# A mixture-of-experts decoder step: four 32-row tiles to a step instead of two 64-row tiles

## The chip, the cores and the metric

The kernel runs on one core of a Trainium2 chip. The metric is device time in microseconds (us) of one execution. Inside the core, PE (TensorE) multiplies matrices, DVE (VectorE) and ACT (ScalarE) copy and compute, POOL (GpSimd) issues gathers and scatters, and SP (SyncE) does nothing but wait and issue transfers. Each of them runs its own program in order, and they meet at semaphores.

## The reference

One step of a two-layer decoder over 592 rows of 1024 channels (16 meta tokens, 512 prompt tokens, 64 sample tokens). Each layer is a token mixer, a layer norm, a mixture of experts and another layer norm. What the change touches is the mixture:

```python
gl = x @ rg_w + rg_b                       # 4 groups, the best one is taken
sel = expert logits of that group          # 8 experts, the best two are taken
hid = silu(x @ w_gate[e]) * (x @ w_up[e])  # 1024 -> 256, per chosen expert e
out = sum over the two e of gate_e * (hid @ w_down[e])   # 256 -> 1024
```

There are 32 experts a layer, with 3 MB of fp32 weights each (1 MB gate, 1 MB up, 1 MB down), and 1184 pairs of a row and an expert. Worked out from the reference's inputs, the rows of experts 0 to 31 are, in layer 0: 53 32 38 22 37 29 30 35 31 33 37 30 32 28 38 25 18 16 17 23 19 24 13 20 61 58 50 58 56 81 79 61; in layer 1: 53 10 35 32 36 28 17 19 15 43 64 5 21 14 54 10 44 15 7 146 78 50 118 192 7 8 1 7 24 5 4 22. No expert is empty, so all 192 MB of weights are read.

## The kernel before

**Tiles and steps.** Each expert's rows are padded to tiles of R = 64 rows, laid out one expert after the other. Two consecutive tiles make one step ("duo") of 128 rows. Layer 0 has 34 tiles, so 17 steps; layer 1 has 38, so 19. On PE, the first tile of a step computes in columns 0 to 63 of the array and the second in columns 64 to 127, with different weights.

**One step, on PE** (`experts`, L1292): `gate_up` (L1304) multiplies by gate and up in NCH = 4 chunks; `turn_x` (L1296) transposes the next step's rows; `turn_hid` (L1335) transposes the hidden rows; `down` (L1319) multiplies by the down weights in FK = 2 chunks. ACT computes the silu (L724) and copies the transposed rows (L704). DVE multiplies (`multiply`, L1777), copies the turned hidden rows (`copy_hidT`, L1781) and the result (`copy_y`, L1771). POOL gathers the rows of step s+2 (`load_x`) and scatters the results of step s (`store_y`).

**The weights** come into a ring of SLOTS = 5 slots of 3 MB, one expert a slot. SP loads expert r into slot r % 5 (`load_expert`, L498): three transfers of 1 MB, on one queue. Before it issues them it waits until expert r-2 has landed, tells the others so (`weights_ready`), and waits until expert r-5, the slot's last owner, has been **copied** out of the slot: `wait_gate_up_copied` and `wait_down_copied` (L515, L519). The first five experts of a layer are loaded ahead, while the mixer and the router still run.

**The copies.** PE never reads the ring. DVE copies gate and up of both tiles of a step into `w_gu` (`copy_gu`, L1758, lines 1764 and 1765: eight copies a step, while the step before is still being multiplied), ACT copies down into `w_dn` (`copy_dn`, L707, four copies a step). `gu_ready` and `dn_ready` count the copied chunks, `gu_used` and `dn_used` the chunks that PE is done with. A slot is thus free as soon as the copies are made, which can be a whole step before the products are.

Of the kernel before, what the change touches and what calls it, by code (L numbers as in the profile page):

```python
# [5 lines left out]
ALU = mybir.AluOpType  # L6
# [4 lines left out]
U32 = mybir.dt.uint32  # L11
# [3 lines left out]
P = 128  # L15
# [5 lines left out]
def build_decoder_step(nc, x_prompt, x_sample, state_a, state_b, meta, sc_w_in, sc_conv_w, sc_w_out,  # L21
# [28 lines left out]
    TILES = (PAIRS - E) // R + E  # L50
    NDUO = -(-TILES // 2)
    CAP = -(-T // R)
    TAB = 56
    assert TILES + 4 <= TAB <= P and PAIRS > 4 * P and TAB % 2 == 0
# [14 lines left out]
    with ExitStack() as ctx:  # L69
# [81 lines left out]
        evens = sb("evens", [P, NDUO])  # L151
# [7 lines left out]
        idt = sb("idt", [P, NDUO])  # L159
        yidx = sb("yidx", [P, NDUO], U32)  # L160
        xidx = sb("xidx", [P, NDUO], U32)
        now = sb("now", [P, 2], U32)
        spare = sb("spare", [P, 1])
        bn = sb("bn", [P, NT, 2, 6])
        mv = sb("mv", [P, NT, 2])
        sd = sb("sd", [P, NT, 2])
# [63 lines left out]
        at = 0  # L230
        w_gu = arena[:, at:at + 2 * NCH * UNIT].rearrange("p (x c n) -> p x c n", x=2, c=NCH)
        at += 2 * NCH * UNIT
        w_dn = arena[:, at:at + 2 * FK * D].rearrange("p (x k n) -> p x k n", x=2, k=FK)
        at += 2 * FK * D
# [9 lines left out]
        at = C * T  # L244
        gate_y = [[arena[:, at + (2 * t + c) * P:at + (1 + 2 * t + c) * P] for c in range(2)] for t in range(NT)]
        assert C * T + 2 * NT * P <= 2 * NCH * UNIT
# [8 lines left out]
        r_pos = work[:, 1024:1024 + 2 * NT * E].rearrange("p (i t e) -> p i t e", t=NT, e=E)  # L255
        r_over = work[:, 1536:1536 + E * CAP].rearrange("p (e i) -> p e i", i=CAP)
        r_low = nc.alloc_sbuf_tensor_at("r_low", [P, 2 * NT, P], BF16, offset=base + 4 * (ARENA - WORK + 2048))
        r_high = nc.alloc_sbuf_tensor_at("r_high", [P, 2, 2 * NT, NDUO], BF16, offset=base + 4 * (ARENA - WORK + 2048 + NT * P))
        r_here = work[:, 3584:3584 + 2 * NT * NDUO].rearrange("p (i n) -> p i n", n=NDUO)
        assert NT * P + 2 * NT * NDUO <= 1536 and 3584 + 2 * NT * NDUO <= WORK  # L260
# [90 lines left out]
        gu_ready, gu_used = [[sem(f"{n}{l}") for l in L] for n in ("gu_ready", "gu_used")]  # L351
        dn_ready, dn_used = [[sem(f"{n}{l}") for l in L] for n in ("dn_ready", "dn_used")]
# [74 lines left out]
        def record(engine, s, first=0, n=2):  # L427

            return nc.values_load_multi_w_load_instructions(tab[0:1, bass.ds(2 * s + (T_RECORD + first), n)],
                                                            engines=(engine,), min_val=0, max_val=E - 1)[1]  # L430

        def last_duo(eng):

            return eng.value_load(tab[0:1, T_LAST:T_LAST + 1], min_val=PAIRS // P - 1, max_val=NDUO - 1)
# [24 lines left out]
        def _(sp):  # L459
# [38 lines left out]
            def load_expert(layer, r, which=None, upto=None):  # L498
# [6 lines left out]
                gate_up = ((s[:, 0:u], w_gate[layer, e1].rearrange("e (p k) f -> p (e k f)", k=C)),  # L505
                           (s[:, u:2 * u], w_up[layer, e1].rearrange("e (p k) f -> p (e k f)", k=C)))
                down = ((s[:, 2 * u:3 * u], w_down[layer, e1].rearrange("e (p k) d -> p (e k d)", k=FK)),)
# [10 lines left out]
            def wait_gate_up_copied(layer, upto):  # L518

                sp.wait_ge(gu_ready[layer], NCH * ((upto + 1) // 2) + 1)  # L520
# [1454 lines left out]
```

## Time and profile before

| | us |
|---|---|
| three runs | 1205.42, 1208.25, 1208.59 (median 1208.25) |
| span of the profiled execution | 1203.8 |
| expert stage of layer 0, first gate product to end of the last down product | 294.10 to 550.79 |
| expert stage of layer 1, the same | 906.72 to 1164.93 |

The page gives the profiled execution's time as its span, from the first to the last instruction; what lies around the span is not in it. The median of the runs is 4.4 us above the span, and the runs themselves lie 1.6 to 4.8 us above it. The two expert stages take 257 and 258 us of the span. The rows of the trace are times from the span's start, except where a row is a table by stretch or by group.

### The profile page before, as it was taken

How to read it: one execution, taken by the hardware profiler on the slowest of the kernel's cores; microseconds unless marked ns; L12 is line 12 of the kernel's file. 1: busy time of each engine (PE TensorE's matmuls, PEld its weight loads, DVE VectorE, ACT ScalarE, POOL GpSimd, SP SyncE). 2: the span in 40 equal slices, each digit the busy share in tenths (PEclk: the TensorE clock that was granted, in tenths of full speed). 3: DMA queues.
4: the chain of work that ended last, by engine and by line, in shares of the span. 5: the costliest groups of instructions: out<-in, count | busy, mean ns of one | idle time of the engine just before them, and what ended most of it. 6: DMA issues, size and time to landing. Idle time of an engine off the chain costs nothing.

```text
span 1203.8 us, 16465 instructions
## 1 busy us (share of the span) xinstructions
PE 1043.0 (87%) x5263; PEld 620.6 (52%) x5263; DVE 637.2 (53%) x1133; ACT 353.8 (29%) x548; POOL 213.0 (18%) x343
## 2 busy tenths in 40 slices
PE   7999998973997878798999899889928997799997
PEld 6999997851332322234677677655413332333342
DVE  2323326566453444262559999773383644455626
ACT  3231225112342333240322132460022433334420
POOL 5333334000121111112400000000001121122130
PEclk9999999995999888899999899999968998999998
DMA  9451202059999999985604121300299999999945
GB/s 286 124 170 71 71 1 108 36 231 376 364 414 406 377 394 412 401 317 221 222 17 140 30 71 64 106 14 35 95 378 377 403 411 390 402 399 372 367 162 210
DMA packets 74652, 284.19 MB, mean 236 GB/s; under 512 B 15787, under 2 KB 34431, under 8 KB 48831
## 3 DMA queue, kind: packets, MB, share of 16 engines
q1 hardware_dynamic: 58312, 242.63, 52.3%
q10 hardware_dynamic: 5383, 20.85, 5.0%
q0 software_dynamic: 10912, 20.10, 4.5%
q8 instruction: 28, 0.46, 0.2%
q14 instruction: 17, 0.14, 0.0%
HBM read 273.53 MB, written 27.26 MB: 250 GB/s over the span
## 4 chain that ended last, share of the span: by engine, by line
PE 57%; DMA 20%; DVE 13%; issue 3%; SPq 2%; ACT 2%; ACTq 0%; DVEq 0%; POOL 0%; POOLq 0%
PE ps L1118 14%; PE ps L1315 12%; DMA ring<-in_moe_w_down_dram 11%; DMA ring<-in_moe_w_up_dram 6%; PE ps L1134 6%; PE ps L1330 6%; PE ps L1166 5%; PE ps L1150 5%; PE ps L1243 3%; DVE arena L1906 2%; DVE ring L1906 2%; PE ps L1301 2%; PE ps L1418 1%; DMA arena<-x_rows_dram,now 1%; SPq L516 1%
## 5 line engine op out<-in xcount | busy, mean ns | idle before, releaser
L1315 PE MATMUL ps<-arena 128*64 128x512 f32 x1152 | 273.2, 630 | 41.0 <-DVE arena L1765 38.8
L1315 PEld LDWEIGHTS ps<-arena 128*64 128x64 f32 x1152 | 87.2, 145 | 222.4 <-issue 159.2
L1764 DVE COPY arena<-ring 128x1024 f32 x144 | 99.0, 687 | 114.4 <-SPq L593 70.0
L1330 PE MATMUL ps<-arena 128*64 128x512 f32 x576 | 131.5, 598 | 21.2 <-DVE arena L1781 21.2
L1134 PE MATMUL ps<-arena,ring 128*128 128x296 f32 x512 | 134.0, 424 | 7.1 <-DVE arena L1884 4.7
L1118 PE MATMUL ps<-hT_hi,w_hi 128*128 128x296 f32 x384 | 116.7, 304 | 7.6 <-PE ps L1118 6.7
L1134 PEld LDWEIGHTS ps<-arena,ring 128*128 128x128 f32 x512 | 99.6, 196 | 39.6 <-DVE arena L1884 5.2
L713 ACT COPY arena<-ring 128x1024 f32 x72 | 75.1, 1043 | 140.6 <-SPq L593 62.0
L1118 PE MATMUL ps<-hT_hi,w_lo 128*128 128x296 f32 x384 | 115.2, 300 | 0.0
L1118 PE MATMUL ps<-hT_lo,w_hi 128*128 128x296 f32 x384 | 115.1, 300 | 0.0
L1765 DVE COPY arena<-ring 128x1024 f32 x144 | 98.6, 685 | 0.0
L1777 DVE TENSOR_TENSOR arena<-arena,ps 128x256 f32<-128x256 f32 x36 | 15.1, 420 | 136.2 <-ACT arena L724 136.2
L1330 PEld LDWEIGHTS ps<-arena 128*64 128x64 f32 x576 | 39.3, 136 | 88.6 <-issue 87.2
L1007 POOL TENSOR_TENSOR w_lo<-ring,w_hi 128x512 fp32r<-128x512 f32 x48 | 62.5, 1302 | 107.4 <-ACT w_hi L668 107.4
L1118 PEld LDWEIGHTS ps<-hT_hi,w_hi 128*128 128x128 f32 x384 | 73.0, 190 | 12.4 <-issue 12.3
L1906 DVE SCALAR_TENSOR_TENSOR ring<-arena,cvec,ring 128x592 f32<-128x592 f32 x95 | 78.6, 827 | 0.0
L714 ACT COPY arena<-ring 128x1024 f32 x72 | 75.0, 1042 | 0.0
L1118 PEld LDWEIGHTS ps<-hT_lo,w_hi 128*128 128x128 f32 x384 | 73.0, 190 | 0.0
L1906 DVE SCALAR_TENSOR_TENSOR arena<-arena,cvec 128x592 f32<-128x592 f32 x88 | 72.9, 828 | 0.0
L1118 PEld LDWEIGHTS ps<-hT_hi,w_lo 128*128 128x128 f32 x384 | 72.8, 189 | 0.0
L1166 PE MATMUL ps<-ring 128*128 128x512 f32 (+1 forms) x160 | 70.6, 593 | 1.4 <-ACT ring L942 1.4
L724 ACT ACTIVATE arena<-ps 128x256 f32<-128x256 f32 x36 | 13.8, 383 | 186.6 <-PE ps L1315 186.6
(288 smaller groups left out, 1295.3 us busy)
## 6 DMA issues: line engine op xcount, KB each, us to landing
ring<-in_moe_w_gate_dram SPq DMA_DIRECT2D x64, 1024.0 KB, 7.9
ring<-in_moe_w_up_dram SPq DMA_DIRECT2D x64, 1024.0 KB, 10.2
ring<-in_moe_w_down_dram SPq DMA_DIRECT2D x64, 1024.0 KB, 10.5
ring<-in_sc_w_in_dram SPq DMA_DIRECT2D x12, 1024.0 KB, 12.2
ring<-y_rows_dram ACTq DMA_DIRECT2D x6, 1024.0 KB, 6.9
ring<-in_cf_w_pw_dram SPq DMA_DIRECT2D x4, 1536.0 KB, 15.5
ring<-in_sc_w_out_dram SPq DMA_DIRECT2D x2, 2048.0 KB, 7.9
x_rows_dram<-ring ACTq DMA_DIRECT2D x8, 512.0 KB, 2.6
```

What stands on the lines that cost most here:

```text
L713: nc.scalar.copy(w_dn[:, 0, k, :], down_chunk(ranks[0], k).rearrange("p s n -> p (s n)"))
L714: nc.scalar.copy(w_dn[:, 1, k, :], down_chunk(ranks[1], k).rearrange("p s n -> p (s n)")).then_inc(dn_ready[l], 1)
L1007: nc.gpsimd.tensor_tensor(w_lo[:, i % 2], raw_chunk(p, c), w_hi[:, i % 2].bitcast(F32), ALU.subtract).then_inc(w_lo_ready, 1)
L1118: last = nc.tensor.matmul(ps[:, pair + a, 0:HALF], w[:, i % 2, kc, :], x[:, k, a * HALF:(a + 1) * HALF], start=(k == 0 and w is w_hi and x ...
L1134: last = nc.tensor.matmul(ps[:, pair + a, 0:HALF], w, hT[:, k, a * HALF:(a + 1) * HALF], start=(k == 0), stop=(k == C - 1))
L1150: last = nc.tensor.matmul(ps[0:n, 2 * (t % 2) + half, :], x[:, j, columns(t)], w, start=(j == 0 and i == 0), stop=(j == C - 1 and i == 2))
L1166: last = nc.tensor.matmul(ps[0:n, 2 * (t % 2) + half, :], mixT[:, j, t * P:t * P + n], w[:, j, :], start=(j == 0), stop=(j == C - 1))
L1315: ins = nc.tensor.matmul(ps[own, B_GU, :], xT_e[:, k, own], w_gu[:, x, c, i * 2 * F:(i + 1) * 2 * F], start=(k == 0), stop=(k == C - 1))
L1330: ins = nc.tensor.matmul(ps[own, B_Y + half, :], hidT[:, k, own], w_dn[:, x, k, half * DH:(half + 1) * DH], start=(k == 0), stop=(k == FK ...
L1764: nc.vector.tensor_copy(as_gu(w_gu[:, 0, c, :]), gu_chunk(ranks[0], c))
L1765: nc.vector.tensor_copy(as_gu(w_gu[:, 1, c, :]), gu_chunk(ranks[1], c)).then_inc(gu_ready[l], 1)
L1906: ins = nc.vector.scalar_tensor_tensor(out=out, in0=src, scalar=cf_tap(k, j), in1=out, op0=ALU.mult, op1=ALU.add)
```

## The change

A step is now four tiles of RT = 32 rows ("quad"), one in each quarter of the array's columns. Layer 0 has 49 such tiles, so 13 steps; layer 1 has 54, so 14. The routing code counts in tiles of 32 (one added instruction lifts an empty expert among the first five to one row).

PE reads the **first** tile's weights in place, out of the ring slot, at an address held in a register (`own_gu`, `own_down`). The other three tiles are staged by chunk into three buffers that go round over the six chunks of a step (four of gate and up, two of down): DVE stages tiles 1 and 2 of the gate and up chunks, ACT tile 3; the six copies of the down chunks are split three and three. One semaphore, `chunk_used`, counts the chunks that PE is done with, and both engines wait on it before they overwrite a buffer. `copy_y` of the step before moves behind the third staged chunk.

Because PE reads a slot in place, SP's waits change from "copied" to "used": a slot's gate and up are now loaded in two halves of channels (four transfers of 512 KB), the first when PE has used chunk 1 of the last step that has a tile of the slot's expert, the second after chunk 3, and down after chunk 5, the last.

```diff
-    R = P // 2
-    TILES = (PAIRS - E) // R + E
-    NDUO = -(-TILES // 2)
+    PER = 4
+    RT = P // PER
+    TILES = (PAIRS - E) // RT + E
+    NQUAD = -(-TILES // PER)
...
+        CHUNK = (PER - 1) * UNIT
+        STAGED = 3
+        staged = arena[:, 0:STAGED * CHUNK].rearrange("p (b x n) -> p b x n", b=STAGED, x=PER - 1)
...
-                down_first = upto is not None and r % SLOTS < 2
-                for part in (down, gate_up) if down_first else (gate_up, down):
+                for half in range(2):
                     if upto is not None:
-                        if part is down:
-                            wait_down_copied(layer, upto)
-                        else:
-                            wait_gate_up_copied(layer, upto)
-                    for dst, src in part:
-                        sp.dma_start(dst, src, **cond).then_inc(slot_loaded[r % SLOTS], 16)
+                        wait_gate_up_used(layer, upto, half)
+                    at = half * KC * F
+                    for first, src in ((0, gate), (u, up)):
+                        sp.dma_start(s[:, first + at:first + at + KC * F], src[:, at:at + KC * F], **cond
+                                     ).then_inc(slot_loaded[r % SLOTS], 16)
+                if upto is not None:
+                    wait_down_used(layer, upto)
+                sp.dma_start(s[:, 2 * u:3 * u], down, **cond).then_inc(slot_loaded[r % SLOTS], 16)
...
-                sp.wait_ge(gu_ready[layer], NCH * ((upto + 1) // 2) + 1)
...
+                steps_over = (upto + (PER - 1)) // PER
+                sp.wait_ge(chunk_used[layer], steps_over * CHUNKS + (chunks - CHUNKS + AHEAD))
...
                     for c in range(NCH):
-                        pe.wait_ge(gu_ready[l], NCH * s + (c + 2))
+                        pe.wait_ge(dve_staged[l], CHUNKS * s + (c + 1))
+                        pe.wait_ge(act_staged[l], CHUNKS * s + (c + 1))
                         for i in range(2):
                             k = 2 * c + i
-                            for x in range(2):
-                                own = slice(x * R, (x + 1) * R)
-                                ins = nc.tensor.matmul(ps[own, B_GU, :], xT_e[:, k, own],
-                                                       w_gu[:, x, c, i * 2 * F:(i + 1) * 2 * F],
+                            for x in range(PER):
+                                own = slice(x * RT, (x + 1) * RT)
+                                if x == 0:
+                                    w = own_gu(rank, c, i)
+                                else:
+                                    w = buffer_of(c)[:, x - 1, i * 2 * F:(i + 1) * 2 * F]
+                                ins = nc.tensor.matmul(ps[own, B_GU, :], xT_e[:, k, own], w,
                                                        start=(k == 0), stop=(k == C - 1))
-                        ins.then_inc(gu_used[l], 1)
+                        ins.then_inc(chunk_used[l], 1)
...
+                def body(s, before=None, second=False):
+
+                    first = before is None
+                    ranks = record(mybir.EngineType.DVE, s, 1, 2)
+                    for c in range(NCH):
+                        if not first or c >= STAGED:
+                            dve.wait_ge(chunk_used[l], CHUNKS * s + (c - STAGED + 1 + AHEAD))
+                        stage_gate_up(s, ranks, c)
+                        if c == STAGED - 1 and not first:
+                            copy_y(before, second)
+                    for k, tiles in enumerate(((1,), (1, 2))):
+                        dve.wait_ge(chunk_used[l], CHUNKS * s + (NCH + k - STAGED + 1 + AHEAD))
+                        stage_down(s, ranks, k, tiles)
+                    multiply(s, first)
```

How the engines' programs stand, at three places. First SP, one expert inside the loading loop of layer 0; `ISA` rows set registers or wait. Before:

```order
L520 ISA
L516 ISA [waits gu_ready0]
L516 DMA ring<-in_moe_w_gate_dram 128x2048
L516 DMA ring<-in_moe_w_up_dram 128x2048
L524 ISA
L516 DMA ring<-in_moe_w_down_dram 128x2048 [waits dn_ready0]
L594 ISA [waits slot_loaded2]
```

and now:

```order
L532 ISA
L523 ISA [waits chunk_used0]
L523 DMA ring<-in_moe_w_gate_dram 128x1024
L523 DMA ring<-in_moe_w_up_dram 128x1024
L532 REGISTER_ALU
L523 ISA [waits chunk_used0]
L523 DMA ring<-in_moe_w_gate_dram 128x1024
L523 DMA ring<-in_moe_w_up_dram 128x1024
L532 REGISTER_ALU
L527 DMA ring<-in_moe_w_down_dram 128x2048 [waits chunk_used0]
L605 ISA [waits slot_loaded4]
```

Three transfers behind two waits on copies became five behind three waits on products; the wait for the next landed expert stands behind all of them, as it did.

Next PE, in the loop over steps of layer 0, from the wait for the rows (`xT_ready`) on. Before:

```order
L1310 ISA [waits hid_done0,xT_ready0]
L1315 MATMUL ps<-arena 64x512 [waits gu_ready0]
L1315 MATMUL ps<-arena 64x512 x3
L1310 REGISTER_ALU
L1315 MATMUL ps<-arena 64x512 [waits gu_ready0]
```

and now one chunk, at the same place:

```order
L1350 ISA [waits act_staged0,dve_staged0]
L1350 MATMUL ps<-ring,arena 32x512
L1350 MATMUL ps<-arena 32x512 x3
L1350 ISA
L1350 MATMUL ps<-ring,arena 32x512
L1350 MATMUL ps<-arena 32x512 x3
L1340 REGISTER_ALU
```

A chunk of four products became one of eight, two of which read the ring at an address that an `ISA` row ahead of them sets.

Last DVE, in the loop over steps of layer 0, after the turned hidden rows are copied. Before:

```order
L429 ISA
L429 TENSOR_LOAD tab
L429 ISA x4
L1760 REGISTER_ALU
L1763 ISA [waits weights_ready]
L1764 ISA [waits gu_used0]
L1764 COPY arena<-ring 128x2x2x256
L1765 ISA
L1765 COPY arena<-ring 128x2x2x256
```

and now:

```order
L439 TENSOR_LOAD tab
L439 ISA x4
L1837 ISA
L1804 REGISTER_ALU [waits chunk_used0]
L1805 ISA [waits weights_ready]
L1805 COPY arena<-ring 128x2x2x256
L1804 REGISTER_ALU
L1805 ISA [waits weights_ready]
L1805 COPY arena<-ring 128x2x2x256
```

The copies of the next step's first chunk still follow the record of its experts, but each of the two tiles now has its own wait for weights.

## Rows read from the trace of the kernel before

**Rows 1.** Busy us by stretch; last three columns: granted clock, DMA share, GB/s.
```profile
core 0: us, PE busy (x) PEld busy (x) DVE busy (x) ACT busy (x) POOL busy (x), PEclk, DMA share, GB/s
294.00:510.00 216.00, 180.92 (x808) 67.62 (x810) 90.60 (x145) 71.40 (x82) 38.76 (x82) 0.92 0.99 395
935.00:1037.00 102.00, 87.33 (x406) 33.16 (x402) 46.15 (x75) 36.21 (x42) 19.68 (x42) 0.97 1.00 402
1037.00:1165.00 128.00, 120.40 (x573) 46.92 (x574) 68.20 (x110) 51.05 (x59) 30.49 (x63) 0.99 0.89 348
```

**Rows 2.** Chain that ended last, end of layer 0's experts: start, us, what.
```profile
497.56 13.63 DMA ring<-in_moe_w_down_dram
...
512.89 7.09 PE ps L1315 x32
...
538.23 6.89 PE ps L1315 x32
...
547.12 3.67 PE ps L1330 x16
```

**Rows 3.** The same chain, layer 1's experts.
```profile
906.72 9.17 PE ps L1315 x32
...
1021.59 14.44 DMA ring<-in_moe_w_down_dram
1037.72 8.50 PE ps L1315 x32
...
1064.47 6.87 PE ps L1315 x32
...
1077.02 6.87 PE ps L1315 x32
...
1161.26 3.67 PE ps L1330 x16
```

**Rows 4.** SP's issues of expert weights in order of time: start, us, what.
```profile
292.05 0.34 SPq L516 DMA_DIRECT2D ring<-in_moe_w_up_dram  x1
...
343.04 0.33 SPq L516 DMA_DIRECT2D ring<-in_moe_w_gate_dram  x1
...
514.31 0.34 SPq L516 DMA_DIRECT2D ring<-in_moe_w_gate_dram  x1
...
952.06 0.33 SPq L516 DMA_DIRECT2D ring<-in_moe_w_gate_dram  x1
...
1039.06 0.33 SPq L516 DMA_DIRECT2D ring<-in_moe_w_gate_dram  x1
```

**Rows 5.** us from issue to landing, issued about 253.5, 292.1 and 514.8.
```profile
ring<-in_moe_w_gate_dram SPq DMA_DIRECT2D x1, 1024.0 KB, 4.9
...
ring<-in_moe_w_up_dram SPq DMA_DIRECT2D x1, 1024.0 KB, 9.6
...
ring<-in_moe_w_up_dram SPq DMA_DIRECT2D x1, 1024.0 KB, 13.8
```

**Rows 6.** Timeline of layer 0's first step: start, us, what, idle before and releaser.
```profile
294.10 1.12 PE L1315 MATMUL ps<-arena 128*64 128x512 f32 x2 [1.10 <-ACT arena L704]
...
300.80 0.69 DVE L1764 COPY arena<-ring 128x1024 f32 x1 [1.43 <-PE ps L1315]
...
304.21 0.69 DVE L1764 COPY arena<-ring 128x1024 f32 x1 [0.42 <-PE ps L1315]
...
310.62 1.22 DVE L1771 COPY arena<-ps 128x1024 f32<-128x1024 f32 x1 [3.76 <-PE ps L1330]
```

**Rows 7.** Groups of the page: count, busy and mean ns, idle before and releaser.
```profile
L1315 PE MATMUL ps<-arena 128*64 128x512 f32 x1152 | 273.2, 630 | 41.0 <-DVE arena L1765 38.8
...
L1777 DVE TENSOR_TENSOR arena<-arena,ps 128x256 f32<-128x256 f32 x36 | 15.1, 420 | 136.2 <-ACT arena L724 136.2
```

**Rows 8.** Timeline of DVE in a step of layer 1 without waits for weights.
```profile
1085.37 0.42 DVE L1781 COPY arena<-ps 128x256 f32<-128x256 f32 x1 [0.60 <-PE ps L1339]
...
1087.25 0.69 DVE L1764 COPY arena<-ring 128x1024 f32 x1 [1.46 <-issue]
...
1087.86 0.69 DVE L1765 COPY arena<-ring 128x1024 f32 x1
```

More of the change, by code:

```diff
@@ L531, in pass_on, with wait_down_used @@
+            def wait_down_used(layer, upto):
+                wait_used(layer, upto, CHUNKS)
             def pass_on(n):
@@ L726, in body @@
                         copy_xT(s + 1)
-                act.sem_inc(dn_ready[l], 1)
-                copy_dn(0, record(mybir.EngineType.Activation, 0), True)
-                last = last_duo(act)
-                copy_xT(0)
+                    stage_down(s, ranks, 1, (3,))
+                last = last_quad(act)
                 body(0, first=True)
@@ L978, in _ @@
                 nc.gpsimd.tensor_copy(dst, dst.bitcast(I32)).then_inc(iota_made, 1)
-            for dst, by in ((steps, R), (evens, 2)):
+            for dst, by in ((steps, RT), (fours, PER)):
                 step(nc.gpsimd.iota(dst[:].bitcast(I32), pattern=[[by, dst.shape[1]]], base=0, channel_multiplier=0))
@@ L1294, in experts @@
                 pe.wait_ge(tab_ready, l + 1)
-                last = last_duo(pe)
+                last = last_quad(pe)
                 def turn_x(s):
@@ L1756, in experts, with stage_gate_up, stage_down @@
                 dve.wait_ge(tab_ready, l + 1)
-                def copy_gu(s, ranks, first):
-                    dve.wait_ge(weights_ready, ranks[1] + (SEQ_EXP[l] + 1))
-                    for c in range(NCH):
-                        if not first:
-                            dve.wait_ge(gu_used[l], NCH * s + (c - NCH + 1))
-                        nc.vector.tensor_copy(as_gu(w_gu[:, 0, c, :]), gu_chunk(ranks[0], c))
-                        nc.vector.tensor_copy(as_gu(w_gu[:, 1, c, :]), gu_chunk(ranks[1], c)).then_inc(gu_ready[l], 1)
+                def stage_gate_up(s, ranks, c):
+                    for x in (1, 2):
+                        if c == 0:
+                            dve.wait_ge(weights_ready, ranks[x - 1] + (SEQ_EXP[l] + 1))
+                        last = nc.vector.tensor_copy(as_gu(buffer_of(c)[:, x - 1, :]), gu_chunk(ranks[x - 1], c))
+                    last.then_inc(dve_staged[l], 1)
+                def stage_down(s, ranks, k, tiles):
+                    for x in tiles:
+                        last = nc.vector.tensor_copy(buffer_of(NCH + k)[:, x - 1, :],
+                                                     down_chunk(ranks[x - 1], k).rearrange("p s n -> p (s n)"))
+                    last.then_inc(dve_staged[l], 1)
                 def copy_y(s, first):
-                    dve.wait_ge(dn_used[l], FK * s + (FK + 1))
+                    dve.wait_ge(chunk_used[l], CHUNKS * s + (CHUNKS + AHEAD))
                     if not first:
@@ L1781, in copy_hidT @@
                     nc.vector.tensor_copy(hidT, ps[:, B_HIDT, 0:F].rearrange("p (k n) -> p k n", k=FK)).then_inc(hidT_ready[l], 1)
-                dve.sem_inc(gu_ready[l], 1)
-                copy_gu(0, record(mybir.EngineType.DVE, 0), True)
-                last = last_duo(dve)
-                copy_gu(1, record(mybir.EngineType.DVE, 1), False)
-                multiply(0, True)
+                def body(s, before=None, second=False):
+                    first = before is None
+                    ranks = record(mybir.EngineType.DVE, s, 1, 2)
+                    for c in range(NCH):
+                        if not first or c >= STAGED:
+                            dve.wait_ge(chunk_used[l], CHUNKS * s + (c - STAGED + 1 + AHEAD))
[6 more added lines that the diff above has]
+                    multiply(s, first)
+                last = last_quad(dve)
+                body(0)
                 copy_hidT(0)
-                copy_y(0, True)
-                with dve.Fori(1, last) as s:
-                    multiply(s, False)
+                body(1, 0, second=True)
+                copy_hidT(1)
+                with dve.Fori(2, last) as s:
+                    body(s, s - 1)
                     copy_hidT(s)
-                    copy_gu(s + 1, record(mybir.EngineType.DVE, s + 1), False)
-                    copy_y(s, False)
-                multiply(last, False)
+                body(last, dve.value_load(tab[0:1, T_LAST + 1:T_LAST + 2], min_val=PAIRS // P - 2, max_val=NQUAD - 2))
                 dve.sem_inc(products_over, 1)
```

190 lines of the change are left out of this document (105 added, 85 removed).

## The prediction

> **What bounds the kernel now.** I read the table by stretch first, then the chain that ended last, then SP's issues. Outside the two expert stages the change moves next to nothing, so the question is what ends these stages. From 294 to 510 us the DMA share is 0.99 at 395 GB/s, from 935 to 1037 it is 1.00 at 402 [rows 1]: weights arrive as fast as they can, and PE waits for them. The chain agrees: before the step at 512.89 and the step at 1037.72 stands a transfer of down weights, which ended 1.7 us (497.56 + 13.63 = 511.19) and 1.7 us (1021.59 + 14.44 = 1036.03) before the first product [rows 2, 3]. Only then is PE the bound: three steps at the end of layer 0 and ten at the end of layer 1, one every 1077.02 - 1064.47 = 12.55 us [rows 2, 3]. There are 36 steps in all, as the 36 multiplications show [rows 7]; the routing gives 17 and 19, and with 32-row tiles 13 and 14.
>
> So nine steps of 12.55 us go away, 113 us of PE time. But in the transfer-bound stretches a step that goes away only leaves PE waiting longer for the same bytes. What counts is when each expert lands, and what PE has left to do after that.
>
> The pace of landing: from 343.04 to 514.31 SP issues the gate weights of 20 more experts, 8.56 us each; from 952.06 to 1039.06 ten more, 8.70 us each [rows 4]. The load of 1 MB into an empty queue takes 4.9 us, in the running queue 9.6 and more [rows 5].
>
> **What a step costs after.** Each product of the code is two instructions (1152 over 36 steps is 32, the code writes 16) [rows 7]. Two tiles run abreast today: 32 instructions of 630 ns mean in 6.87 us, and the first two start together at 294.10 and both are over after 1.12 us [rows 3, 6]. I take it that four quarters run abreast as two halves do, so that the product time of a step stays the same and the step stays at 12.55 us. DVE makes 11 copies a step in place of 8, at a pitch of 1087.86 - 1087.25 = 0.61 us [rows 8]: 6.7 us, with 1.22 for the result [rows 6], 0.42 and 0.42 [rows 7, 8] and 1.46 of reading the step's record [rows 8] 10.2 us of 12.55, and it waits for PE's chunks in between at 0.42 us each [rows 6]. I cost this at nothing; its cover is thin (about 0.6 us after four such waits), so up to 1.5 us a step goes into the range. PE reads the step's record too, which costs between nothing (its queue of products hides it) and DVE's 1.46 us; I take nothing, the nearest case in which products are queued ahead, and keep both ends. The added routing instruction and wider tables are tenths of a us a layer: nothing.
>
> **What the slots cost.** Before, a slot is free when it has been copied. Now it is free when PE has used it, gate and up in halves after chunks 1 and 3, down after the whole step. SP issues in order, so everything behind a waiting transfer waits too: the later experts, and also the signal that the next expert has landed, since that stands behind the waiting transfers in SP's program.
>
> First term, once a layer. Expert 5 goes into expert 0's slot. Before, its last transfer was issued at 292.05, while the first step had not begun, and landed 9.6 us later, at 301.65 [rows 4, 5]. Now its halves wait for chunks 1 and 3 of the first step, which PE left at about 300.8 and 304.2, and its down weights for the end of the step, at about 310.6 [rows 6]; with 4.9 us [rows 5] they land at 315.5. The stream is late by **13.9 us**, in both layers alike (the first step of layer 1 takes 9.17 us for the same products [rows 3]).
>
> Second term, once for each step with four different experts. Let its first product be at T; its last expert landed at T - 1.7. One further expert fits into the fifth slot and lands at T - 1.7 + 8.56 = T + 6.9; the one after should land at T + 15.4, but its down weights are issued at T + 12.55 and land at T + 17.4, 2.0 us late. A step after a long wait runs longer: 8.50 us of gate products at 1037.72 in place of 6.87, and 9.17 at 906.72 [rows 3], so 1.6 to 2.3 more, while the granted clock of the transfer-bound stretch is 0.92 [rows 1]. I take 2.0 + 1.6 = **3.6 us**, between 2.0 and 4.3. A step with three different experts has two loads in hand, until T + 15.4, and costs nothing. By the routing, layer 0 has three such steps (experts 10 to 13, 17 to 20, 21 to 24), layer 1 has two before its heavy experts (5 to 8, 11 to 14) and one after (26 to 29).
>
> **Layer 0.** The last expert lands at 514.75 + 13.8 = 528.5 now (its up weights are issued 0.44 us behind gate) [rows 4, 5]. After: 528.5 + 13.9 + 3 x 3.6 = 553.2. Two steps follow, since its first tile shares a step with expert 30 and its second is alone: 553.2 + 1.7 + 2 x 12.55 = 580.0 against 547.12 + 3.67 = 550.8 [rows 2]. **+29.2 us.** Where 64-row tiles were nearly full (experts 24 to 31), smaller tiles save no step.
>
> **Layer 1.** The step that needs expert 19 starts at 1037.72 now [rows 3]; after, at 1037.72 + 13.9 + 2 x 3.6 = 1058.8. Experts 17 to 25 are then six steps: 1058.8 + 75.3 = 1134.1. The slot of expert 23 (six tiles) was held until then, so expert 28 lands at 1134.1 + 4.9 = 1139.0, expert 29 at 1147.7, and the step of 26 to 29 starts at 1149.4. It ends at 1149.4 + 12.55 + 1.6 = 1163.6; only now can the down weights of 31 go into 26's slot: 1168.5. The last step runs from 1170.2 to 1184.4, against 1161.26 + 3.67 = 1164.9 [rows 3]. **+19.5 us.** The PE-bound tail does shrink, from ten steps to eight, but two late loads cost more.
>
> **Sum.** 29.2 + 19.5 = 48.7 us. The profiled span is 1203.8 and the median run 4.4 us above it; I add the sum to the median: 1208.25 + 48.7 = **1257 us**.
>
> By its own unknowns the forecast lies between 1235 (no second term and no longer products after waits: layer 0 +18.4, layer 1 +9) and 1285 (4.3 us a step, and 1.5 us on each of the dozen steps that stand in the chain).
>
> **Rivals.**
>
> *Faster: the ring is deep enough.* If SP's new waits end before the queue runs dry, weights land as they do now. Then layer 0 ends at 528.5 + 1.7 + 25.1 = 555.3, +4.5; in layer 1 expert 31 would land 12 x 8.70 after expert 19 (1036.03), at 1140.4, and the one step left ends at 1154.7, -10.2. Together -5.7: **1202.5**. For it: in the last stretch the DMA share is only 0.89 [rows 1], so there is air to catch up. Against it: the first term needs no model at all; expert 5 cannot be issued before products that run at 300.8 to 310.6 [rows 6]. It decides for this side if the pace after a stall is under 8.0 us an expert, so that 14 us are made up over 26 experts. The bytes are the same and the share is 0.99. Chance 0.07; within 0.3% of now (3.6 us, about what a measurement of this kernel can tell from no change) 0.03.
>
> *The quarters don't run four abreast.* With only two at a time, gate and down products double: 6.87 + 3.67 is 10.5 more, 23.1 us a step. Then PE alone needs 13 and 14 steps of 23.1, 300 and 323 us, against 257 and 258 from 294.10 to 550.79 and 906.72 to 1164.93 [rows 2, 3, 6]: +108, **1316 or more**, since slots are held longer too. For it: no row has four tiles. Against it: two halves do overlap (32 instructions of 630 ns would be 20.2 us in a row, and they take 6.87 [rows 3, 7]). Chance 0.10. The Trainium skill, page "TensorE: Matmul & The Clock Gate", Part 3, says that matmuls start and end in strict program order; as a product's two instructions stand next to each other, that rule would let only neighbours overlap and give this rival's time. The pair at 294.10, which ends together, speaks for halves that pass each other, so I don't give it more.
>
> *Smaller: only part of the stall stays,* because the later rows' gathers give the queue room: 1214 to 1235, chance 0.12.
>
> **How the numbers follow.** Forecast 0.68 (1235 to 1285), smaller 0.12, two abreast 0.10, faster 0.07, same 0.03. Slower by over 0.3%: 0.90. The range leaves out two abreast, faster and same: 1214 to 1290.
>
> **What would show it.** In the changed profile: SP's issues of down weights waiting for PE (`chunk_used`); expert 5's down weights issued near 310; slices of the expert stages with a DMA share below 0.9 in layer 0; 13 + 14 steps; gate products of a step still near 6.9 us; PE steps at 12.6 us where it doesn't wait. Gate products near 13.7 us would make the second rival true; an expert stage of layer 1 shorter than 258 us would make me wrong on the ring.

## The result, and the profile after

| kernel | median of the runs, us | ratio to the kernel before, 95% interval |
|---|---|---|
| before | 1206.84 | |
| changed | 1267.45 (1264.2 to 1269.5) | 1.0513 (1.0468 to 1.0559) |

The median before is now of four runs; the 1208.25 above was of three of them. The change makes the kernel 5% slower, by 60.6 us where 48.7 were forecast. The profiled span is 1267.7 us, 63.9 above the one before. The expert stage of layer 0 now lies from 296.82 to 589.47 (292.7 us in place of 256.7), that of layer 1 from 945.16 to 1228.15 (283.0 in place of 258.2), so 36.0 and 24.8 us of the 63.9 are in the two stages. Layer 0's stage also begins 2.7 us later, but a duo kernel below begins at 296.33 too, so that isn't shown to be the change's.

The table by stretch of the changed kernel, with the columns of [rows 1]:

```profile
294.00:512.00 218.00, 117.92 (x856) 37.92 (x854) 69.05 (x108) 65.90 (x71) 23.18 (x48) 0.75 0.90 341
1098.00:1180.00 82.00, 73.15 (x636) 26.31 (x632) 51.85 (x82) 49.04 (x53) 21.68 (x36) 0.98 0.99 383
1180.00:1228.00 48.00, 26.43 (x204) 7.94 (x204) 17.33 (x27) 15.62 (x17) 8.77 (x15) 0.76 0.78 282
```

Layer 0's long stretch moved 395 GB/s at a DMA share of 0.99 before [rows 1]; now it is 341 at 0.90, with PE busy 118 us in place of 181. Both engines wait for each other. The chain that ended last, in layer 0 (start, us, what), names them in turn:

```profile
388.20 9.89 PE ps L1350 x64
...
400.37 3.68 PE ps L1369 x32
...
404.06 0.33 SPq L527
...
406.92 0.33 SPq L523
...
409.06 9.62 DMA ring<-in_moe_w_down_dram
...
420.30 9.20 PE ps L1350 x64
...
535.67 9.54 PE ps L1350 x64
...
551.13 6.87 PE ps L1350 x64
...
563.89 6.87 PE ps L1350 x64
...
576.66 6.91 PE ps L1350 x64
```

The step of experts 10 to 13 runs from 388.20. When its last product ends, SP issues the down weights of expert 15 (404.06), then the load of expert 16 (406.92 to 409.06), and the next step waits for that. Before, the chain from 361 to 511 was transfers, one behind the other. What the engines waited for says the same; SP from 300 to 540, then PE from 290 to 592 (engine, line, releaser: us in total, times, longest):

```profile
SPq L523 <- PE ps L1350: 43.7, 10, 15.1
SPq L604 <- DMA ring<-in_moe_w_down_dram: 37.4, 13, 4.7
SPq L527 <- PE ps L1369: 35.5, 9, 4.7
```

```profile
PE ps L1350 <- ACT arena L720: 101.6, 9, 25.1
PE ps L1369 <- DVE arena L1829: 10.2, 13, 0.8
```

SP waits 79 us for products, PE 102 us for copies that wait for weights. In layer 1 the chain has these steps:

```profile
945.16 9.60 PE ps L1350 x64
...
1097.84 8.36 PE ps L1350 x64
...
1112.12 6.87 PE ps L1350 x64
...
1124.88 6.87 PE ps L1350 x64
...
1163.22 6.87 PE ps L1350 x64
...
1172.35 3.68 PE ps L1369 x32
...
1192.37 8.87 PE ps L1350 x64
...
1213.79 8.46 PE ps L1350 x64
...
1224.47 3.68 PE ps L1369 x32
```

Where PE doesn't wait, a step takes 1124.88 - 1112.12 = 12.76 us, with 64 instructions of gate and up products (two to a product) in the same 6.87 us that 32 took [rows 3]: four quarters do run abreast. There are 27 steps, as the page's group of products read in place shows (432 are 16 a step), and before those products PE sat idle for 191 us, where it was 41 before all of them [rows 7]:

```profile
L1350 PE MATMUL ps<-ring,arena 128*32 x432 | 228.6, 690 | 191.4 <-ACT arena L720 182.1
```

The two long gaps at the end are the late loads of experts 28 and 29, and of 31.

### The profile page after: what moved, and what is told of

Same layout as the page of the kernel before. It is cut to its first block, busy times and chain, and to the rows that moved or that the text cites. A ratio compares the mean times of both kernels' runs of the same rounds, so it can differ in the third digit from the quotient of the medians.

```text
span 1267.7 us, 18705 instructions
## 1 busy us (share of the span) xinstructions
PE 951.4 (75%) x6037; PEld 565.3 (45%) x6038; DVE 634.2 (50%) x1117; ACT 389.1 (31%) x575; POOL 199.1 (16%) x289
## 4 chain that ended last, share of the span: by engine, by line
PE 59%; DMA 15%; DVE 12%; SPq 4%; issue 4%; ACT 3%; POOL 1%; ACTq 1%; DVEq 0%; POOLq 0%
PE ps L1350 16%; PE ps L1136 12%; DMA ring<-in_moe_w_down_dram 11%; PE ps L1369 7%; PE ps L1152 5%; PE ps L1184 5%; PE ps L1168 4%; PE ps L1261 2%; DVE arena L1965 2%; PE ps L1319 2%; DVE ring L1965 2%; SPq L523 2%; DMA arena<-x_rows_dram,now 1%; PE ps L1210 1%; ACT arena L720 1%
## 5 line engine op out<-in xcount | busy, mean ns | idle before, releaser
L1350 PE MATMUL ps<-ring,arena 128*32 x432 | 228.6, 690 | 191.4 <-ACT arena L720 182.1
L1805 DVE COPY arena<-ring 128x1024 f32 x216 | 137.2, 690 | 269.4 <-SPq L604 132.7
L1350 PE MATMUL ps<-arena 128*32 128x512 f32 x1296 | 228.8, 690 | 0.0
L1350 PEld LDWEIGHTS ps<-ring,arena 128*32 128x32 f32 x432 | 52.1, 125 | 357.4 <-issue 357.4
L720 ACT COPY arena<-ring 128x1024 f32 x108 | 109.3, 1045 | 299.8 <-SPq L604 182.2
L1369 PE MATMUL ps<-ring,arena 128*32 x216 | 97.6, 595 | 21.3 <-DVE arena L1829 21.3
L1369 PE MATMUL ps<-arena 128*32 128x512 f32 x648 | 98.1, 595 | 0.0
L725 ACT COPY arena<-ring 128x1024 f32 x81 | 82.1, 1045 | 29.7 <-PE ps L1350 29.7
L1136 PEld LDWEIGHTS ps<-hT_hi,w_hi 128*128 128x128 f32 x384 | 72.4, 189 | 13.4 <-issue 12.1
L1811 DVE COPY arena<-ring 128x1024 f32 x81 | 53.6, 690 | 43.4 <-PE ps L1350 43.4
L1037 POOL COPY now<-xidx 128x1 uint32 (+1 forms) x27 | 4.8, 179 | 413.5 <-DVE xidx L1774 210.6
```

The costliest lines, as they stand in the source:

```text
L720: nc.scalar.copy(as_gu(buffer_of(c)[:, 2, :]), gu_chunk(rank, c)).then_inc(act_staged[l], 1)
L725: last = nc.scalar.copy(buffer_of(NCH + k)[:, x - 1, :], down_chunk(ranks[x - 2], k).rearrange("p s n -> p (s n)"))
L1136: last = nc.tensor.matmul(ps[:, pair + a, 0:HALF], w[:, i % 2, kc, :], x[:, k, a * HALF:(a + 1) * HALF], start=(k == 0 and w is w_hi and x ...
L1350: ins = nc.tensor.matmul(ps[own, B_GU, :], xT_e[:, k, own], w, start=(k == 0), stop=(k == C - 1))
L1369: ins = nc.tensor.matmul(ps[own, B_Y + half, :], hidT[:, k, own], w, start=(k == 0), stop=(k == FK - 1))
L1805: last = nc.vector.tensor_copy(as_gu(buffer_of(c)[:, x - 1, :]), gu_chunk(ranks[x - 1], c))
```

## The experiments

The theory is that of the forecast: a slot that is held until PE has used it makes SP issue late, so that the transfer queue runs dry. The rivals: the quads themselves cost (staging, products), the five transfers in place of three, or the clock that falls while PE waits. Each ratio is to the kernel before on the same chip, whose medians were 1202.0 to 1203.9 us.

| run | median, us | ratio to the kernel before, 95% interval |
|---|---|---|
| e1_duo_held | 1223.55 | 1.0166 (1.0133 to 1.0199) |
| e2_down_staged | 1254.47 | 1.0430 (1.0393 to 1.0468) |
| e3_quad_noload | 1048.97, one run | |
| e4_duo_noload | 1145.86, one run | |
| e5_two_staged | 1300.15 | 1.0799 (1.0769 to 1.0828) |
| e6_six_slots | 1240.86 | 1.0311 (1.0289 to 1.0333) |
| e7_kept_busy | 1263.83 | 1.0485 (1.0448 to 1.0522) |
| e8_staged_busy | 1251.01 | 1.0364 (1.0307 to 1.0420) |
| e9_whole_loads | 1253.94 | 1.0414 (1.0354 to 1.0474) |
| e10_busy_later | 1259.34 | 1.0455 (1.0398 to 1.0512) |
| e11_quad_again, the changed kernel | 1269.82 | 1.0538 (1.0479 to 1.0598) |
| e12_halves_together | 1278.56 | 1.0626 (1.0606 to 1.0647) |

One measure is used throughout: how much later than in the kernel before SP issues an expert's first gate transfer, in layer 0 (one row of SP's issues minus the same row of before; in us). Each profile is of one execution, and the stage's own later start, 2.7 us in the changed kernel, is in it:

| expert | changed | e1 | e2 | e6 | e9 | e10 | e12 |
|---|---|---|---|---|---|---|---|
| 14, before the step of 10 to 13 lets go | 12.0 | 10.4 | 8.3 | 5.4 | 8.7 | 12.8 | 13.5 |
| 18 | 18.4 | 10.1 | 11.7 | 6.1 | 11.9 | 20.1 | 21.6 |
| 21 | 15.9 | 8.6 | 10.3 | 5.4 | 9.6 | 18.6 | 18.8 |
| 25, after the step of 17 to 20 | 24.2 | 9.2 | 13.4 | 6.9 | 14.8 | 22.8 | 25.5 |
| 31, after the step of 21 to 24 | 30.8 | 9.3 | 18.2 | 8.2 | 19.5 | 26.9 | 32.4 |

The last line comes from these rows, of the changed kernel, e1 and e6 in this order, beside 514.31 of the kernel before [rows 4]:

```profile
545.15 0.33 SPq L523 DMA_DIRECT2D ring<-in_moe_w_gate_dram  x1
```

```profile
523.63 0.34 SPq L515 DMA_DIRECT2D ring<-in_moe_w_gate_dram  x1
```

```profile
522.54 0.33 SPq L527 DMA_DIRECT2D ring<-in_moe_w_gate_dram  x1
```

### Held slots alone, in the kernel before

Shown are the waits; besides, down no longer goes ahead of gate and up for the slots 0 and 1.

```diff
-                        if part is down:
-                            wait_down_copied(layer, upto)
-                        else:
-                            wait_gate_up_copied(layer, upto)
+                        if part is down:
+                            sp.wait_ge(dn_used[layer], FK * ((upto + 1) // 2) + 1)
+                        else:
+                            sp.wait_ge(gu_used[layer], NCH * ((upto + 1) // 2))
```

> The kernel before with one thing changed: SP's waits in the loading loop are for products (gate and up after the last gate-and-up chunk of the slot's last step, down after its last down chunk), not for copies; gate and up always go ahead of down. Steps, tiles, copies and sizes of transfers stay. If held slots are what costs: expert 5 lands 13.9 us late in each layer (315.5 in place of 301.65), and nothing is lost later, because a step of two tiles holds at most two slots and three further loads, 25.7 us, are in hand against 12.55 + 4.9 us. Layer 0 ends 13.9 us later, so does layer 1's landing before its ten steps in a row: 1206.8 + 27.8 = 1235 us, 1228 to 1242. Rival, the cost comes from the quads themselves (staging, small transfers): 1203 to 1211.

Measured: 21.6 us slower, 1223.55, below the range of 1228 to 1242. The lag is there from expert 5 on and doesn't grow; it shrinks from 13 to 9. In the profile, layer 0 ends 12.8 us later, of which 2.2 are the later start of its stage, and layer 1 another 10.2; the stages themselves last 10.6 us (296.33 to 563.64) and 12.1 us (917.65 to 1187.95) longer. So the first term is real and needs no quads; it is a little smaller than 13.9, because the stream catches up some us on its way. What the new order of down, gate and up adds to it wasn't separated.

### One slot more

Two staging buffers in place of three make room in the arena for a sixth slot, which takes experts 5, 11, 17 and so on; the control has two buffers and five slots. Shown is the core of both edits; the rest moves buffers.

```diff
-    SLOTS = 5
+    SLOTS = 6
-        STAGED = 3
+        STAGED = 2
```

> The changed kernel with two staging buffers in place of three, which makes room in the arena; five slots as before. A control for the run with six slots. Waits for slots stay as they are, so the stretches that wait for weights should keep their length; steps in a row get longer, since a buffer must be refilled within one chunk's products (1.72 us) by two copies of 0.6 us or one of 1.05 us and a wait of 0.67: perhaps 1 to 2 us a step on some ten steps. 1268 to 1290 us, likeliest 1278.

> Two staging buffers, and in the room that they leave a sixth slot: expert r goes into slot r % 6, its waits are for expert r-6, expert 5 is loaded without a wait. The run with the first tile's down weights staged suggests that a held slot costs the time in which the transfer queue is dry, from the landing of what is in hand to the first half of the next expert after chunk 1. With one slot more a step with four experts has two loads in hand, until 15.4 us after its first product, and its first half is free after 3.4 to 6.2 us: never dry. Held slots: the stream is about 6 us late once a layer in place of 13 growing to 31; layer 0 ends 24 us earlier than with five slots, layer 1 some 15 before its heavy experts and 16 in its last two steps: about 55 us under the control with two buffers and five slots. Rival, small transfers, SP's longer program or the staging cost the time: within 10 us of that control.

Measured: the sixth slot is worth 59.3 us, about as expected, and the lag stays between 5 and 8 us: the steps with four experts cost next to nothing now, 0.7 to 1.5 us each. The table by stretch of e6, beginning with the step of experts 10 to 13 at 382.04:

```profile
382.00:386.00 4.00, 3.96 (x20) 1.00 (x24) 0.15 (x1) 0.86 (x2) 0.00 (x0) 0.50 1.04 425
386.00:390.00 4.00, 4.00 (x36) 0.97 (x32) 2.44 (x4) 1.92 (x2) 0.00 (x0) 0.86 1.01 409
390.00:394.00 4.00, 3.24 (x26) 1.55 (x18) 2.32 (x4) 3.43 (x5) 0.70 (x3) 1.00 1.02 414
```

and the same step of the changed kernel, from 388.20 (last column GB/s):

```profile
388.00:392.00 4.00, 3.79 (x20) 1.02 (x24) 0.00 (x0) 1.81 (x3) 0.00 (x0) 0.50 1.03 426
392.00:396.00 4.00, 4.00 (x32) 1.02 (x28) 1.99 (x3) 2.16 (x3) 0.00 (x0) 0.76 0.21 86
396.00:400.00 4.00, 3.56 (x30) 1.65 (x22) 2.12 (x4) 2.04 (x3) 0.37 (x2) 1.00 0.85 293
```

With five slots the queue is dry from 392 to 396 (86 GB/s); with six it isn't. So held slots, through the dry queue, are shown as the cause of 59.3 of the 96.3 us that the control loses against the kernel before. That they are also most of the 60.6 us, with three buffers, follows from the lag in the table and from e1, not from this run. The control was 10 us slower than the upper end of what I expected, 1290: with two buffers a step in a row takes 574.60 - 560.21 = 14.39 us, in its chain, so its slots are held for longer too:

```profile
560.21 3.64 PE ps L1351 x32
...
567.00 3.68 PE ps L1370 x32
...
574.60 3.64 PE ps L1351 x32
```

### Down weights let go earlier

```diff
-                                    w = own_down(rank, k, half)
+                                    w = own_dn[:, k, half * DH:(half + 1) * DH]
...
-                    wait_down_used(layer, upto)
+                    staged_by = (upto + (PER - 1)) // PER * CHUNKS
+                    sp.wait_ge(dve_staged[layer], staged_by)
+                    sp.wait_ge(act_staged[layer], staged_by)
```

DVE makes the two copies more, and ACT's last copy of a step moves ahead of the silu.

> The changed kernel, but the first tile's down weights are staged too (two buffers of their own, DVE copies them), and SP's wait for a slot's down weights is for the staging of its last step. Gate and up of the first tile are still read in place. Held slots: the last wait of an expert then ends about when the gate products end, not with the step; in the step at 388.20 that is about 398 in place of 404.06, 5.7 us earlier. First load of each layer 5.7 us earlier, each step with four experts costs about 0 in place of 5.4: layer 0 22 us less, layer 1 17 us less before its heavy experts and 12 in its last two steps: 1267.5 - 51 = 1216, 1208 to 1230. Rival, the late loads come from the split into five transfers behind three waits or from gate and up alone: 1255 to 1268. If DVE, with two copies more, becomes the bound of the steps in a row, those are over 13.2 us, in place of 12.77.

Measured: 13 us less than the changed kernel, not 51; at 1254.5 it lies next to the rival's range. The down weights were issued at 395.56 in the step at 384.94, about as early as I expected, yet the lag still grew by 3 to 5 us in each step with four experts. My reckoning was wrong: it took the last transfer's issue plus 4.9 us as the landing. The first transfer waits for chunk 1, and the queue was dry until then, as the table by stretch of e2 shows (last column GB/s); what was not sent in that time wasn't made up within the step.

```profile
389.00:393.00 4.00, 4.00 (x40) 1.19 (x36) 2.59 (x5) 2.71 (x4) 0.00 (x0) 0.93 0.28 102
```

### The pace without loads

Both kernels with the load of a reused slot replaced by its count (80 for five transfers, 48 for three), so that experts 5 to 31 aren't loaded:

```diff
+                if upto is not None:
+                    sp.sem_inc(slot_loaded[r % SLOTS], 80)
+                    return
```

> The changed kernel without the loads of experts 5 to 31 and their waits for slots: the loading loop only counts, and the products of later experts run on the weights of the first five (so the result is another). What is left is the pace of the steps. If four quarters run abreast and the copies hide: 13 and 14 steps of 12.77 us, 166 and 179 us for the expert stages in place of 292.7 and 283.1: 1267.5 - 231 = 1037 us, 1030 to 1050. If staging bounds the steps when weights are there at once: steps over 13.5 us and over 1056. If only two tiles ran abreast: 23 us a step, about 1260.

> The kernel before without the loads of experts 5 to 31 and their waits, in the same manner as the quads without loads: 17 and 19 steps of 12.55 us, 213 and 238 us in place of 257 and 258: 1206.8 - 63 = 1144 us, 1138 to 1150. The difference to the quads without loads is what the nine steps are worth when weights cost nothing, about 107 us. If the difference is much smaller, the quads' own steps are longer than thought and part of the 60 us isn't in the loads.

Measured: 1049 and 1146, one execution each, a difference of 97 us. In the expert stages alone it is 105.5 us (170.4 and 181.7 us in place of 216.3 and 241.4), close to the 107 reckoned; the other 9 us lie outside the stages. The quads' chain shows steps of 454.11 - 441.34 = 12.77 us with the weights there at once:

```profile
441.34 6.87 PE ps L1353 x64
...
454.11 6.91 PE ps L1353 x64
```

So the staging hides, the quads' own steps are as thought, and the nine steps saved are worth about 105 us of PE. Little of it is seen in the real kernel, where weights set the pace.

### The clock

The timeline of PE in the changed kernel, first groups of the step at 388.20 and two later ones (four instructions, one that reads the ring and three that read the arena, start together):

```profile
388.20 1.06 PE L1350 MATMUL ps<-ring,arena 128*32 x1 [10.45 <-ACT arena L720]
388.21 1.08 PE L1350 MATMUL ps<-arena 128*32 128x512 f32 x3
389.06 1.06 PE L1350 MATMUL ps<-ring,arena 128*32 x1
...
394.05 0.59 PE L1350 MATMUL ps<-ring,arena 128*32 x1
...
394.48 0.59 PE L1350 MATMUL ps<-ring,arena 128*32 x1
```

After 10.45 us of waiting the granted clock is 0.50 (the stretch from 388 above), the level of 1.2 GHz, and groups follow each other in 0.86 us; at 394.05 they follow in 0.43, at 2.4 GHz. Two kernels keep PE busy with useless products ahead of such steps:

```diff
+                        if busy:
+                            rank3 = pe.value_load(tab[0:1, bass.ds(PER * s + (T_RECORD + PER - 1), 1)], ...)
+                            pe.wait_ge(weights_ready, rank3 + SEQ_EXP[l])
+                            keep_busy(4, busy)
                         gate_up(s, rank, False)
```

> The changed kernel, with 24 small products of no use (about 8 us) on PE ahead of each step that waits for weights (steps 1 to 9 of layer 0, 1 to 6 of layer 1), from the moment when all but the step's last expert has landed. In the changed kernel such a step's gate products take 8.4 to 10 us in place of 6.87, as the first ones run at half the granted clock (0.85 us a group of four in place of 0.43, until 393.3 in the step at 388.20), and every slot is held that much longer. If that is part of the cost: gate products near 7 us in those steps, halves free 3 us earlier, each step with four experts 3 us cheaper: 1267.5 - 15 = 1252, 1245 to 1262. If the clock is only a consequence of waiting and the loads set the pace anyway: 1264 to 1272.

> Both at once: the first tile's down weights staged, and PE kept busy ahead of the steps that wait. The queue was still dry in the former alone (389.5 to 392.5 about the step at 384.94), since the first half waits 6.3 us for chunk 1. At the full clock it waits 3.4 us, so the queue shouldn't run dry in steps with four experts: some 17 us under the run with staged down weights alone (1254.5): 1237, 1228 to 1246. If the two gains don't add: 1248 to 1258.

> The changed kernel with PE kept busy ahead of steps 4 to 9 of layer 0 and 2 to 6 of layer 1 only. In the run that kept PE busy from step 1 the lag of SP's issues grew by 3 to 5 us in each step with four experts, in place of 6.2 to 6.6, but 5.55 us of useless products stood on the chain of step 1 in both layers. Without those: 3 x 2.3 in layer 0 and 2 x 2.3 in layer 1 less than the changed kernel, 1267.5 - 11.5 = 1256, 1250 to 1262. If 1263 or more, the clock isn't part of the cost that can be taken back.

Measured: e7 lies 3.6 us under the changed kernel, short of its range and not to be told from nothing (1.0485 against 1.0513, with intervals that overlap). e8 was expected 17 us under e2 and lies 3.5 under it (1.0364 against 1.0430, intervals that overlap): the two gains don't add. In e7 the useless products stood on the chain of step 1, where nothing was to be waited for:

```profile
312.54 5.55 PE ps L1118 x48
```

Left out there (e10), the gain is 10.5 us against the changed kernel on the same chip. Its timeline of PE shows where it worked and where it didn't:

```profile
378.97 5.62 PE L1118 MATMUL ps<-ones,ident 128*128 128x128 f32 x48 [0.50 <-SPq L604]
389.23 1.06 PE L1350 MATMUL ps<-ring,arena 128*32 x1 [4.63 <-ACT arena L720]
...
446.32 7.26 PE L1118 MATMUL ps<-ones,ident 128*128 128x128 f32 x48 [9.79 <-SPq L604]
455.40 0.61 PE L1350 MATMUL ps<-ring,arena 128*32 x1 [1.83 <-ACT arena L720]
```

At 455.40 and at 492.43 the products start at the high level, the gate products of the step take 7.07 us (10.03 and 9.98 in the changed kernel), and the lag grows by 4.2 and 4.1 us, where it grew by 8.3 and 6.6. At 389.23 they start at the low level, as PE had stood idle 4.63 us again, and the lag grows by 7.3. So the clock is part of the cost, some 10 us of it; it follows from the waiting and lengthens the next wait, since slots are held for longer.

### Three transfers or five

```diff
-                for half in range(2):
-                    if upto is not None:
-                        wait_gate_up_used(layer, upto, half)
...
+                if upto is not None:
+                    wait_gate_up_used(layer, upto, 1)
+                for first, src in ((0, gate), (u, up)):
+                    sp.dma_start(s[:, first:first + u], src, **cond).then_inc(slot_loaded[r % SLOTS], 16)
```

> The changed kernel with gate and up loaded whole again: three transfers of 1 MB, gate and up after chunk 3, down after chunk 5. If the cost of a held slot is the time in which the queue is dry, the wait for the first transfer of a slot grows from chunk 1 to chunk 3, in a step after a long wait from 6.2 to 9.8 us, while the down weights still end the load after chunk 5: more dry time, but mostly the same last transfer. 0 to 1.5 us for each of the steps that stand in the chain, 1264 to 1284, likeliest 1272. Rival, the split into five transfers or SP's five issues an expert cost part of the 60 us: below 1262.

> The changed kernel once more, beside the two others on one chip: 1267 us, 1262 to 1272.

This went against me: whole loads behind one wait are 15.9 us faster than halves behind two (1253.9, where 1264 to 1284 were expected). The next run keeps that one wait and has halves again:

```diff
-                    if upto is not None:
-                        wait_gate_up_used(layer, upto, half)
+                    if upto is not None and half == 0:
+                        wait_gate_up_used(layer, upto, 1)
```

> The changed kernel with its five transfers an expert, but both halves of gate and up behind one wait for chunk 3, as in the run with whole loads. That run was 16 us under the changed kernel although its first transfer starts later. If this comes from the size of the transfers (512 KB moved 230 to 310 GB/s at a DMA share of 0.8 to 1.0 after the dry time, 1 MB moved 370 to 430), this run keeps the slow refill and starts later too: 1268 to 1280, a ratio to the kernel before of 1.05 to 1.065. If it comes from the halves being apart in time (one half alone in the queue while the other waits for chunk 3), this run behaves as the one with whole loads: 1250 to 1260, a ratio of 1.035 to 1.048.

Measured: 1278.6, ratio 1.0626 against 1.0414. With the same waits, five transfers cost 24.6 us more than three (on two chips; 25.5 by the ratios); sending the first half earlier gains some 9 to 11 us of it back (1278.6 against 1269.8 and 1267.5). The table by stretch after the dry time, of e12 with halves (first issue at 399.97), then of e9 with whole loads (393.27):

```profile
398.00:402.00 4.00, 3.20 (x30) 1.66 (x26) 2.14 (x4) 2.04 (x4) 0.74 (x3) 1.00 0.21 62
402.00:406.00 4.00, 3.52 (x32) 0.85 (x29) 0.00 (x0) 0.69 (x1) 0.66 (x1) 1.00 0.96 284
```

```profile
388.00:392.00 4.00, 4.00 (x44) 1.19 (x40) 2.56 (x5) 2.92 (x3) 0.00 (x0) 1.00 0.17 71
392.00:396.00 4.00, 3.20 (x28) 1.58 (x22) 1.47 (x4) 2.34 (x3) 1.41 (x3) 1.00 0.40 119
396.00:400.00 4.00, 2.78 (x28) 0.68 (x20) 0.55 (x1) 0.00 (x0) 0.00 (x0) 1.00 1.04 419
```

Into a queue that was dry, four transfers of 512 KB move 284 GB/s at a DMA share of 0.96, two of 1 MB 419, both in 4 us that begin 2 to 3 us after the first issue; in the full queue the halves move no less than whole loads did before (426 from 388 to 392, against 395 to 402 [rows 1]). A half has 4 KB a partition and a whole load 8, so the size of the pieces changes with the number of transfers, and the runs don't tell these apart. SP's program is the second part: from the down issue of one expert to that of the next it took 409.06 - 404.06 = 5.0 us in the changed kernel, 402.74 - 398.84 = 3.9 in e9, and after a stall that stands on the chain. The rows of e9:

```profile
398.84 0.33 SPq L524
...
402.74 9.41 DMA ring<-in_moe_w_down_dram
```

How the 24.6 us divide between the two wasn't separated. The dry time alone doesn't give the loss: e9's queue was dry for longer, from 388 on, and yet its lag grew by 3.2 us over that step (8.7 to 11.9), where the changed kernel's grew by 6.4.

e9 and e11, on one chip, also divide the loss. The changed kernel again (e11) is 66.3 us over the kernel before, 1203.5 there. Whole loads (e9) take 15.9 of that back, so 50.4 are left without the split; holding the slots in two-tile steps costs 21.6 (e1, on another chip).

## Why the prediction was right, and which term was too small

- **What bounds.** Right in the main: the weights' stream, and the nine steps saved bring nothing where PE waits for it. But PE sets the pace in more places than I said: the first five steps of layer 0 stand on the chain of before one behind the other too (310.57, 323.13, 335.69, 348.25, one every 12.56 us), with the DMA share at 0.93 to 1.01, and so do the first two of layer 1.
- **Four quarters abreast, copies hidden.** Right. A step in a row takes 12.77 us in place of the 12.55 assumed: 0.2 us on some ten steps. The thin cover held with three buffers; with two it did not (14.39).
- **First term, 13.9 us a layer.** Right in kind and nearly in size. Expert 5's down weights were issued at 312.12, where 310.6 was reckoned for a stage that begins 2.7 us earlier. e1 shows 10.6 and 12.1 us in the stages for this term alone. In the changed kernel the lag before the first step with four experts was 12.0, or 9.3 without the stage's later start, so the term was some 2 to 5 us too large.
- **Second term, 3.6 us for each step with four experts.** This is the term that was mis-sized: the lag grew by 18.8 us over three such steps in layer 0, 6.3 each, beyond my upper end of 4.3. I took such a step to last 12.55 + 1.6 us; it lasted 404.06 - 388.20 = 15.86, with gate products of 9.89. That alone makes 5.4. What I hadn't seen is that the queue refills slowly in 512 KB pieces, and that SP's program stands on the chain. Splitting the loads was in my reckoning only as an earlier release, never as a cost. With whole loads (e9) the lag grew by 10.8 us over the same three steps, 3.6 each: the size that I had reckoned, though two of those steps lasted over 15.5 us, longer than the 14.15 that I took.
- **Layer 0.** +29.2 forecast, +36.0 in the stage. The end is set otherwise than I said: the last four steps, from 535.67, run one after the other on PE, so that the landing of expert 28 decides and not that of 31. The first term was too large and the second too small; that the sum came this close is in part luck.
- **Layer 1.** +19.5 forecast, +24.8 measured. Set against its stage's start (38.4 us later than before), the step that needs expert 19 was due at 1058.8 and came at 1097.84 - 38.4 = 1059.4, the last step at 1170.2 and 1175.4, the end at 1184.4 and 1189.8. So up to there the two terms together came out, 21.7 us against 21.1. Of the 5.4 us more at the end, 2.9 are the six steps in a row of experts 17 to 25: they took 1172.35 + 3.68 - 1097.84 = 78.2 us in place of 75.3, since the first began after a wait (1112.12 - 1097.84 = 14.28) and the others took 12.77. Only the rest, some 2 us, is in the late loads and the step with four experts after them.
- **Rivals.** "Two abreast" falls with the 6.87 us. "The ring is deep enough" is wrong for five slots; e6 shows that it takes six, and even then 5 to 8 us of lag remain. "Smaller" is wrong too.

No run beat the kernel before; e6 is still 37 us over it (1240.86 against 1203.86), and what of that is lag and what the longer steps wasn't separated. Six slots together with whole loads wasn't tried; with two staging buffers its steps in a row would, by e5, be those of 14.39 us.

## What to carry to other kernels

Reading a loaded buffer in place saves a copy, but the buffer is then free only when the slow consumer is done: count what the loader still has in hand at that moment, in us of transfer, before counting what the consumer saves. The price of a held buffer was here the time in which the queue is dry plus the refill after it, not the lateness of its last transfer alone. Where a queue can run dry, fewer and larger transfers may be worth more than an earlier start of the first piece: compare both on the chip.

## What the runs showed of the hardware

- Four instructions, one for each quarter of the array's columns, start within some 10 ns of each other, and the next four 0.43 us later at the high level of the clock; a step's gate and up products take 6.87 us, as they did with two halves. The Trainium skill, page "TensorE: Matmul & The Clock Gate", Part 3, lets matmuls start and end in strict program order; with each product's two instructions next to each other I had read a doubled time out of that rule. The trace doesn't bear that reading out: 64 instructions take 6.87 us. The rows give times and not the order in which a product's two instructions stand in the program, so they neither confirm nor refute the rule itself.
- A queue that had been dry refilled at 284 GB/s with transfers of 512 KB and at 419 with 1 MB, while in a full queue halves moved 409 to 426 (e6 and the changed kernel) and whole loads 395 to 402 [rows 1]. The Trainium skill, page "DMA: Bandwidth & Descriptors", section "Bandwidth", advises batches of 1 MiB or more; the runs agree with it after a stall, and show no gain from the larger ones in the full queue.
- The low level of the clock after a wait cost about 3 us of gate products in a step (9.89 in place of 6.87). In the two steps of layer 0 that began at the high level in e10 they took 7.07 us in place of 10.03 and 9.98, and the lag grew by 4.1 and 2.5 us less.
